# Order of the small matmuls in a gated-linear-attention output stage, eight cores

**Trace summary.** The page is one execution under the profiler, slowest core; times in us unless marked ns, Lnnn a source line. Parts: engine busy times, 40 slices in busy tenths (PEclk is TensorE's granted clock), DMA queues, the critical chain, the costliest instruction groups (busy, mean ns, idle before and its releaser), DMA issues.

```text
span 810.8 us, 10257 instructions; the slowest of 8 cores (804.7 to 810.8 us)
## 1 busy us (share of the span) xinstructions
PE 786.4 (97%) x4403; PEld 557.2 (69%) x4403; DVE 486.2 (60%) x391; ACT 424.7 (52%) x378; POOL 31.2 (4%) x49
## 2 busy tenths in 40 slices
PE   6999999999999999999999999999999999999995
PEld 6999989887888878964425666666666666665553
DVE  4773343524433425311347888888888888877785
ACT  5932243414335316223137767777776777757665
POOL 0020000011000010100100000000000000000001
PEclk9999999999999999999999999999999999999998
DMA  8865567376332455999998999999999999999994
GB/s 253 298 202 158 156 180 206 95 194 206 134 145 84 162 181 229 320 304 341 307 292 310 312 342 342 342 342 322 344 346 346 318 343 346 343 321 344 336 342 130
DMA packets 35376, 215.18 MB, mean 265 GB/s; under 512 B 5043, under 2 KB 5622, under 8 KB 16244
## 3 DMA queue, kind: packets, MB, share of 16 engines
q1 hardware_dynamic: 32964, 204.56, 75.9%
q0 software_dynamic: 2224, 9.70, 4.0%
q10 hardware_dynamic: 144, 0.27, 0.1%
HBM read 212.75 MB, written 1.78 MB: 265 GB/s over the span
## 4 chain that ended last, share of the span: by engine, by line
PE 74%; DMA 17%; ACT 3%; DVE 3%; SPq 1%; issue 1%; POOL 0%; DVEq 0%; ACTq 0%
PE psum L619 19%; PE psum L621 19%; PE psum L620 18%; PE psum L685 5%; DMA w_raw_high_place<-in_w_gate 4%; DMA w_raw_low_place<-in_w_up 4%; DMA tab<-in_w_down 4%; PE psum L627 4%; DMA general<-in_cache_kT 2%; DMA general<-in_xT 2%; PE psum L634 2%; PE psum L655 2%; SPq L580 1%; PE psum L1183 1%; DVE w_lo L592 1%
## 5 line engine op out<-in xcount | busy, mean ns | idle before, releaser
L592 DVE TENSOR_TENSOR w_lo_in<-w_raw,w_hi_in 128x1536 fp32r<-128x1536 f32 (+4 forms) x59 | 93.8, 1597 | 152.2 <-ACT w_hi_in L587 152.0
L587 ACT ACTIVATE w_hi_in<-w_raw 128x1536 fp32r<-128x1536 f32 (+4 forms) x59 | 78.8, 1342 | 133.7 <-PE psum L621 59.7
L619 PE MATMUL psum<-w_hi_in,inputs_split 128*128 128x384 f32 (+4 forms) x432 | 148.4, 344 | 0.1
L620 PE MATMUL psum<-w_hi_in,inputs_split 128*128 128x384 f32 (+4 forms) x432 | 145.2, 336 | 0.0
L621 PE MATMUL psum<-w_lo_in,inputs_split 128*128 128x384 f32 (+4 forms) x432 | 145.0, 336 | 0.0
L619 PEld LDWEIGHTS psum<-w_hi_in,inputs_split 128*128 128x128 f32 (+2 forms) x432 | 76.7, 177 | 18.6 <-issue 15.4
L619 PE MATMUL psum<-w_hi,h_high_part 128*72 128x512 f32 x220 | 87.1, 396 | 1.9 <-DVE w_lo L592 1.6
L621 PE MATMUL psum<-w_lo,h_high_part 128*72 128x512 f32 x220 | 86.6, 394 | 0.0
L620 PE MATMUL psum<-w_hi,h_low_part 128*72 128x512 f32 x220 | 86.4, 393 | 0.0
L620 PEld LDWEIGHTS psum<-w_hi_in,inputs_split 128*128 128x128 f32 (+2 forms) x432 | 76.8, 178 | 3.0
L621 PEld LDWEIGHTS psum<-w_lo_in,inputs_split 128*128 128x128 f32 (+2 forms) x432 | 76.7, 178 | 3.1
(11 more groups left out here) (301 smaller groups left out, 1174.3 us busy)
## 6 DMA issues: line engine op xcount, KB each, us to landing
w_raw<-in_w SPq DMA_DIRECT2D x45, 768.0 KB, 6.8
general<-in_w_up SPq DMA_DIRECT2D x14, 1024.0 KB, 20.1
general<-in_w_gate SPq DMA_DIRECT2D x13, 1024.0 KB, 23.9
general<-in_w_down SPq DMA_DIRECT2D x11, 1024.0 KB, 23.3
w_raw<-in_w_down SPq DMA_DIRECT2D x8, 1024.0 KB, 24.3
w_raw_high_place<-in_w_gate SPq DMA_DIRECT2D x7, 1024.0 KB, 16.4
w_raw_high_place<-in_w_down SPq DMA_DIRECT2D x7, 1024.0 KB, 31.3
w_raw_low_place<-in_w_down SPq DMA_DIRECT2D x7, 1024.0 KB, 23.2
```

What stands on the lines that cost most here:

```text
L587: act.activation(w_hi[split_slot(i)][:, x], raw[raw_slot(i)][:, x], ACT.Copy).then_inc(whi_done, 1)
L592: dve.tensor_tensor(w_lo[split_slot(i)][:, x], raw[raw_slot(i)][:, x], w_hi[split_slot(i)][:, x].bitcast(F32), ALU.subtract).then_inc(wlo_ ...
L619: pe.matmul(out, a_hi_, b_hi_, start=first, stop=False, skip_group_check=True)
L620: pe.matmul(out, a_lo_, b_hi_, start=False, stop=False, skip_group_check=True)
```

**Starting point.**

- time, median of 3 runs: 810.84 us (809.88 to 813.87)
- the profiled execution: 812.98 us, span of the slowest core 810.8 us
- spans of the cores: 804.7 to 810.8 us
- PE (TensorE) busy: 786.4 us, 97% of the span
- VectorE (DVE) busy: 486.2 us, 60%
- ScalarE (ACT) busy: 424.7 us, 52%
- DMA: 215.18 MB, mean 265 GB/s
- chain that ended last: PE 74%, DMA 17%, ACT 3%, DVE 3%

**Computes.**

```python
def step(S, inp):
    qc, kc, vc, gc = inp
    b = jnp.cumsum(gc, axis=2)
    qe = qc * jnp.exp(b)
    ke = kc * jnp.exp(-b)
    A = jnp.where(tril, jnp.einsum('bhid,bhjd->bhij', qe, ke), 0.0)
    o = jnp.einsum('bhij,bhjv->bhiv', A, vc) + jnp.einsum('bhid,bhdv->bhiv', qe, S)
    bl = b[:, :, -1:, :]
    S = jnp.exp(bl)[:, :, 0, :, None] * S + jnp.einsum('bhjd,bhjv->bhdv', kc * jnp.exp(bl - b), vc)
    return S, o
...
mix = jnp.concatenate([out_a, out_b, out_c], axis=-1)
x = x + jnp.einsum('btm,md->btd', mix, w_o)
h2 = rmsnorm(x, norm2_g)
f = jax.nn.silu(jnp.einsum('btd,df->btf', h2, w_ffn_gate)) * jnp.einsum('btd,df->btf', h2, w_ffn_up)
x = x + jnp.einsum('btf,fd->btd', f, w_ffn_down)
```

**Modification.** The state products of the second and third chunk alternate by head, and both signals to the waiting engines are given after the last head. In the output stage the loop over chunks becomes the inner one, so that a head's three pieces follow each other. The number and the shapes of the matmuls stay.

```diff
-            def chunk_products(c, bank):
+            def chunk_product(c, bank, h):
                 r = slice(CHUNK * c, min(CHUNK * c + CHUNK, MINE))
-                for h in range(HC):
-                    mm = pe.matmul(head(bank, h)[0:DK], kd[r, DK * h:DK * h + DK], vc[r, 4, DV * h:DV * h + DV], start=True, stop=True)
-                mm.then_inc(s_mm, 1)
+                return pe.matmul(head(bank, h)[0:DK], kd[r, DK * h:DK * h + DK], vc[r, 4, DV * h:DV * h + DV], start=True, stop=True)
...
-            chunk_products(0, 4)
+            for h in range(HC):
+                mm = chunk_product(0, 4, h)
+            mm.then_inc(s_mm, 1)
             o_chunks(5)
             pe.wait_ge(s_ev, HC)
             pe.wait_ge(s0_ev, 2)
-            chunk_products(1, 4)
-            chunk_products(2, 6)
+            for h in range(HC):
+                of_1 = chunk_product(1, 4, h)
+                of_2 = chunk_product(2, 6, h)
+            of_1.then_inc(s_mm, 1)
+            of_2.then_inc(s_mm, 1)
...
-            for c in range(3):
-                r = slice(CHUNK * c, min(CHUNK * c + CHUNK, MINE))
-                state = (S[0], S[1], s0)[c]
-                for h in range(HC):
+            for h in range(HC):
+                for c in range(3):
+                    r = slice(CHUNK * c, min(CHUNK * c + CHUNK, MINE))
+                    state = (S[0], S[1], s0)[c]
                     mm = pe.matmul(head(4, h)[r], qkT[0:DK, 0, h, r], state[0:DK, DV * h:DV * h + DV], start=False, stop=True, skip_group_check=True)
             mm.then_inc(o_mm, 1)
```

**After the run.** About level: a run takes 0.29% less time than it did.

The kernel after takes 808.86 us (median of 21 runs) against 811.10 us for the kernel before on the same chip. The ratio is 0.9971 with a 95% interval of 0.9960 to 0.9982, so the change saves 2.35 us (0.0029 x 811.1; 1.5 to 3.2 us). The prediction on record was 809.1 us. In some runs of every kernel, 4 of the 21 of the kernel after, cores of one die had a lower clock and took longer; the ratios and the differences leave these out, the medians do not.

The account below looks back on a forecast made before the run. Weight transfers were taken to bound the end, with TensorE's order of work freeing their buffers. Outputs 1.3 and state products 0.8 gave TensorE 2.1 us, 1.7 counted: 810.8 - 1.7 = 809.1 us, range 806.0 to 812.3.

Parts of the forecast that it names:

- The state products: GLA state products of second and third chunk: 16 records, in pairs 1.3 to 1.5 us instead of 2.20, 0.8 us less.
- within 0.5%: Whole kernel: time changes by no more than 0.5% either way, chance 0.74; faster 0.16, slower 0.10.
- The output pieces: GLA output on TensorE: 24 records of 192 columns, in threes 1.46 us instead of 2.76, 1.3 us less.
- The way to a slower kernel: Pairs and threes gain nothing, second chunk's products end 0.8 us later, push VectorE, transfers meet differently: about 813.5 us.
- What carries the saving to the end: Earlier TensorE fills DMA gaps (shares 0.87 at 390-400, 0.90 at 425-450 us), so the saturated stretch starts earlier.
- How much arrives: At the kernel's end: most of TensorE's 2.1 us gain, taken as 1.7 us.

**Why the prediction was right, and what it left out.**

The measured ratio of 0.9971 (0.9960 to 0.9982) is a saving of 2.35 us (1.5 to 3.2), at 808.86 us; 809.1 us had been forecast, a saving of 1.7 us, "within 0.5%" as the likeliest outcome. That the two times are only 0.2 us apart is partly luck: the forecast was counted from 810.8 us, the median of three runs, and the median of 21 is 811.1 us. The savings differ by 0.65 us.

**Main cause.** TensorE's work in the GLA part of the output stage got 2.07 us shorter, because pieces that use different parts of the array now follow each other and run together: 16 records of state products take 1.47 us in place of 2.20, and 24 of outputs 1.42 us in place of 2.76. The time of this stage is handed on, to what TensorE does later and to the weight transfers alike. With 5.2 us of added TensorE work at this place the kernel took 5.0 us more (3.9 to 6.2); with 6.4 us less it took 5.5 us less (3.9 to 7.0). With the output loops exchanged alone it gained 1.05 us (0.2 to 1.9), with the products alternated alone 1.05 us (0.3 to 1.8).

**The output pieces: right.** It was forecast that the outputs of four heads, three pieces at a time, need 1.46 us. They take 1.42 us. Three records, one with the first chunk's state and two with the others, start within 0.01 us of each other, and the next three 0.16 us later.

**The state products: right, with a doubt that was not needed.** The estimate was 1.3 to 1.5 us, with the remark that a pair of row pieces over the same 96 output columns might not overlap as well. The pairs take 1.47 us, as long as the eight records of the first chunk alone, so the second product of each pair adds nothing. The pairs write different PSUM banks. The Trainium skill, TensorEngine Tiling (Array Packing), section Gotcha 1: PSUM Pressure, says that row tiles write to different banks and cannot access the same one at a time. This kernel keeps to that with banks 4 and 5 beside 6 and 7; no run here tried one bank.

**The way to a slower kernel: it did not come.** The fear was that the second chunk's products, whose signal now comes after both chunks, would end 0.8 us later and push VectorE, for 813.5 us in all. VectorE starts 1.57 to 1.58 us after the products do, before and after. Only 0.8 of the 2.7 us of that case had been worked out.

**What carries the saving to the end: right.** The prediction said that the end hangs on weight transfers, and that an earlier TensorE fills gaps of the DMA queue ahead of the stretch in which it is fully busy. Both are seen. On the slowest core of the changed kernel TensorE's last wait ends with a weight transfer. The DMA share from 400 to 425 us, averaged over the cores, rose from 0.92 to 0.96; with 5.2 us of added work in the output stage it was 0.81, and with 6.4 us less work there than before it was 0.98. One of the last weight transfers was asked for 366.9 us after the start of the second chunk's products in the changed kernel, 373.8 us with the added work and 362.9 us with the 6.4 us less. TensorE's waits for weights stayed near 3 us in all of them. Had only TensorE moved and not the transfers, the added work would have used up these waits first and cost 5.2 - 3 = 2.2 us, not 5.0.

**How much arrives: not settled.** The prediction handed on 1.7 of the 2.1 us and gave no reason for the part that it kept back. The measured 2.35 us (1.5 to 3.2) holds 1.7 us as well as the full 2.07. From the kernel with 6.4 us less work, 5.4 of them behind the start of those products, to the one with 5.2 us more, TensorE's own time from there on goes up by 10.6 us and the measured time by 10.2 us (mean of the eight cores), which speaks for nearly the whole, from one execution each.

**What was left out: how near the second bound is.** With 5.6 us of additional TensorE work in the middle of the feed-forward part, where DMA is fully busy, the kernel took 2.9 us more (1.8 to 4.1), and a second 5.6 us cost all of its time. So the weight transfers set the end only by about 3 us; beyond that it is TensorE's own work. From 450 to 700 us TensorE is busy without a break on every core, and its waits lie behind that. The chain of the kernel before showed one transfer of 31.34 us near the end, but TensorE was busy for 31.06 us of it. A long transfer in a chain says that a wait ended with it, not that its length could be gained.

**What stays open.** The runs don't separate the 2.07 us of the stage from the measured 2.35 us; the difference is inside the interval. That the profiled execution of before was about 2 us slower than its median goes with 338 to 341 GB/s in place of 341 in the feed-forward part; why it moved less was not looked into.

**What to carry to other kernels.**

Where small matmuls use different rows or columns of the array, order the loop so that neighbours differ in them, not in the head: here the same instructions then took half to two thirds of the time. To know what that is worth, ask whether the stage lies ahead of both the later work of the engine and the transfers that it releases; here it did, and nearly the whole of a change there arrived. When an engine at 97% and a DMA queue at 100% run side by side, put a measured delay into the middle of the stretch, once and twice: what the first costs less than the second is the slack, here 5.6 - 2.9 = 2.7 us.

**What the runs showed that had not been expected.**

- Two products with 32 and 8 rows over the same 96 columns cost as much as one: 16 records in 1.47 us, and the 8 records of the first chunk in 1.47 us as well.
- TensorE's slack against fully busy weight transfers is small. The kernel with 5.6 us of additional work in the feed-forward part lost 2.9 us, and with the second 5.6 us all eight cores grew from 420.5 to 426.1 us between the products and the end.
- The order before had some overlap of its own where one chunk gave way to the next. The first chunk's eight product records take 1.47 us, and the 16 of the second and third took 2.20 us, not 2.94. In the outputs of the kernel before it shows in the starts: a record with a later chunk's state (`general`) starts at 397.29 us, ahead of the last three with the first chunk's (`gla_late`; the first of the three starts at 397.45 us), although it stands behind them in the program.

```profile
396.61 1.00 PE L1234 MATMUL psum<-gla_late,general 96*32 96x192 f32 x5
...
397.29 0.35 PE L1234 MATMUL psum<-general 96*32 96x192 f32 x1
...
397.45 0.33 PE L1234 MATMUL psum<-gla_late,general 96*32 96x192 f32 x1
...
397.48 0.33 PE L1234 MATMUL psum<-general 96*32 96x192 f32 x1
```
